# The opening of a two-layer attention and convolution backbone on 8 cores: order of its first chain, cut of its x transfers, and width of its mask matmuls

## The edit

- The 8 channel blocks of x come in transfers of 3, 3, 1 and 1 blocks in place of four of 2; engines that square a block wait for its transfer.
- The modulation sum and scale of block 0 stand between the two halves of the spread; `norm0` of block 0 and the first k matmuls stand ahead of the rows of the second pair of modulation tiles. Before, those rows came first.
- The k weight tile (`u == 0`) is ordered among the loads behind the first pair of modulation tiles, where before it came first. ScalarE still copies its high half after the root. VectorE makes its low half inside `norm0` of block 0, behind the scaling of the first part; before, behind the reciprocal. TensorE waits for the high half before its first k matmul and for the low half before its second.
- The two masked sides of a head are added by one matmul with 2 x 128 columns in place of two with 128.

```diff
--- before.py
+++ after.py
@@ -13,7 +13,6 @@
 import numpy as np
 from concourse import mybir
 from contextlib import ExitStack
-from itertools import product
 
 F32 = mybir.dt.float32
 F32R = mybir.dt.float32r
@@ -69,8 +68,8 @@
 MORE = 2 * WS
 BANKS = 4
 EARLY = 8
-XCHUNKS = 4
-XK = KT // XCHUNKS
+CHUNKS = ((0, 3), (3, 6), (6, 7), (7, 8))
+XCHUNKS = len(CHUNKS)
 GROUPS, ROWS = 4, 32
 PART = KEYS // 2 // GROUPS
 MID = 5
@@ -267,15 +266,18 @@
                 def rows_at(j):
                     return [("row", early[j], 0), ("row", early[j], 1)] if j < KT else []
 
+                def scale_at(j):
+                    return [("modsum", early[j]), ("modk", j)] if j < KT else []
+
                 def summed(j):
-                    return [("modsum", early[j]), ("modk", j), ("norm0", j)] if j < KT else []
+                    return scale_at(j) + [("norm0", j)] if j < KT else []
 
                 def first(kind, j):
                     return [("first", kind, j)]
 
                 it += [("square", j) for j in range(KT)]
-                it += [("stat", 0, 0), ("rstd", 0, 0)] + rows_at(0) + [("spread", 0), ("spread", 1)]
-                it += summed(0) + rows_at(1) + first("k", 0) + summed(1) + rows_at(2) + first("v", 0)
+                it += [("stat", 0, 0), ("rstd", 0, 0)] + rows_at(0) + [("spread", 0)]
+                it += scale_at(0) + [("spread", 1), ("norm0", 0)] + first("k", 0) + rows_at(1) + summed(1) + rows_at(2) + first("v", 0)
                 for j in range(1, KT):
                     it += summed(j + 1) + first("k", j) + rows_at(j + 2) + first("v", j) + first("q", j - 1)
                 it += first("q", KT - 1)
@@ -437,9 +439,11 @@
         at = {("row", item[1].n) if item[0] == "row" else item: n for n, item in enumerate(self.items)
               if item[0] == "norm0" or item[0] == "row" and item[2]}
         opening = [(at["row", j], at["row", j]) for j in range(WS)] + [(at["row", KT - 1], at["norm0", KT - 2])]
-        opening[0] = (self.items.index(("stat", 0, 0)), self.items.index(("rstd", 0, 0)))
         for t in self.split:
-            if t.u <= WS:
+            order = None
+            if t.u == 0:
+                after, low, order = self.items.index(("stat", 0, 0)), None, at["row", 0]
+            elif t.u <= WS:
                 after, low = opening[t.u]
             else:
                 after = self.split[t.ws_before()].ends
@@ -451,7 +455,7 @@
                     low = next(n for n in range(after + 1, len(self.items)) if self.items[n][0] in ("slot", "norm"))
             self.low_after.setdefault(low, []).append(t)
             self.split_after.setdefault(after, []).append(t)
-            t.begins = after
+            t.begins = after if order is None else order
 
         self.tiles.sort(key=lambda t: (t.begins, t.split))
         for n, t in enumerate(self.tiles):
@@ -499,6 +503,10 @@
 
     def find(self, kind, layer, i):
         return next(t for t in self.tiles if (t.kind, t.layer, t.i) == (kind, layer, i))
+
+
+def chunk_of(k):
+    return next(n for n, (a, b) in enumerate(CHUNKS) if a <= k < b)
 
 
 def norm_parts(layer):
@@ -884,7 +892,7 @@
 
             sp.dma_start(vec[:], vec_in).then_inc(vec_got, 16)
             for n in range(XCHUNKS):
-                k = slice(n * XK, (n + 1) * XK)
+                k = slice(*CHUNKS[n])
                 sp.dma_start(xs[:, k], xs_in[:, k]).then_inc(x_got[n], 16)
                 sp.dma_start(xo[:, k], xo_in[:, k]).then_inc(x_got[n], 16)
             for t in plan.tiles:
@@ -977,7 +985,7 @@
                 if kind == "square":
 
                     k = item[1]
-                    act.wait_ge(x_got[k // XK], 32)
+                    act.wait_ge(x_got[chunk_of(k)], 32)
                     to = squares(k)
                     wait(act, sq_used, k - 2)
                     act.activation(to[:, 0:STORE], xs[:, k, :], ACT.Square).then_inc(sq_ready, 1)
@@ -1328,7 +1336,7 @@
                 if kind == "square":
 
                     k = item[1]
-                    dve.wait_ge(x_got[k // XK], 32)
+                    dve.wait_ge(x_got[chunk_of(k)], 32)
                     wait(dve, sq_used, k - 2)
                     dve.tensor_tensor(squares(k)[:, STORE:KEYS], xo[:, k, :], xo[:, k, :], ALU.mult)\
                         .then_inc(sqo_ready, 1)
@@ -1356,6 +1364,8 @@
                         if k:
                             dve.wait_ge(hl_ready, norm_before(0, part, k - 1) + 1)
                         scaled(0, part, k, hf[:, part])
+                        if k == 0 and part == 0:
+                            low(plan.split[0])
                         if k == 0 and part:
                             lowered(0, part - 1, k, hf[:, part - 1])
                     for part in range(3) if k else (2,):
@@ -1734,13 +1744,15 @@
                     t = plan.find(kind, 0, 0)
                     if k == 0:
                         pe.wait_ge(acc_ready, 2)
-                        wait_split(pe, t)
+                        pe.wait_ge(w_hi, t.u + 1)
                     for n, part in enumerate(t.parts):
                         pe.wait_ge(hh_ready, norm_before(0, n, k) + 1)
                         o = src(part)
                         a, c = h_of(part), slice(part.col, part.col + part.w)
                         hi, lo = (halves(t, x)[:, k * P:(k + 1) * P] for x in range(2))
                         pe.matmul(o, hi, a[:, 0, k, c], start=(k == 0 and n < 2), stop=False, skip_group_check=True)
+                        if k == 0:
+                            wait_split(pe, t)
                         pe.matmul(o, lo, a[:, 0, k, c], start=False, stop=False, skip_group_check=True)
                         pe.wait_ge(hl_ready, norm_before(0, n, k) + 1)
                         last = pe.matmul(o, hi, a[:, 1, k, c], start=False, stop=(k == KT - 1), skip_group_check=True)
@@ -1791,10 +1803,11 @@
                             masked = st.lat and key < CTX_BLK * BLK
                             pe.matmul(o, q, kS[:, 0, g, key:key + n], start=True, stop=False)
                             last = pe.matmul(o, q, kS[:, 1, g, key:key + n], start=False, stop=not masked)
-                    for h, x in product(range(2), (0, 2)) if st.lat else ():
-                        at = st.at + h * st.W + st.place(h, x)
-                        last = pe.matmul(pS[:, at:at + BLK], ident_b[:], mask[:, 2 * (st.block - 1) + x // 2, :],
-                                         start=False, stop=x == 2)
+                    for h in range(2) if st.lat else ():
+                        at = st.at + h * st.W + st.place(h, 0)
+                        sides = pS[:, at:at + LAT].rearrange("p (x t) -> p x t", x=3)[:, 0:3:2]
+                        last = pe.matmul(sides, ident_b[:], mask[:, 2 * (st.block - 1):2 * st.block, :],
+                                         start=False, stop=True)
                     last.then_inc(scores_done, 1)
                 elif kind == "turn":
                     st = item[1]
```

## What the kernel has to compute

```python
for l in range(DEPTH):                                  # DEPTH = 2, D_MODEL = 1024
    mod_x = silu(c) @ w_mod[l] + b_mod[l]               # and mod_c from c_ctx
    shift_x, scale_x, gate_x = split(mod_x, 3)
    hx = rms_norm(x, norm_w[l]) * (1.0 + scale_x) + shift_x
    hc = rms_norm(ctx, norm_w[l]) * (1.0 + scale_c) + shift_c
    px = project(hx, w_in[l])                           # conv inputs, q, k, v, gates
    pc = project(hc, w_in[l])
    # latent queries: keys of 3 blocks, |q_pos - k_pos| <= 128, plus 256 context keys
    s_loc = jnp.where(allowed, s_loc, NEG)
    attn_x = sink_softmax(s_loc, s_ctx) @ v
    out_x = mixer_output(px, attn_x, ...)               # gated conv + attention, w_o
    ctx = ctx + gate_c * out_c                          # first layer only
    x = x + gate_x * out_x
return rms_norm(x, final_norm_w)
```

## The kernel as it stood

| | us |
|---|---|
| median of 3 runs | 686.0 (682.94 to 686.76) |
| the profiled execution: time / span of its slowest core | 677.2 / 675.4 |
| spans of the cores | 662.4 to 675.4 |
| TensorE busy | 647.3 (96%) |
| VectorE busy | 448.7 (66%) |
| ScalarE busy | 257.8 (38%) |
| chain that ended last, share of TensorE | 85% |
| TensorE busy, 0 to 23 us / 23 to 31 / 31 to 37 / 37 to 45 | 6.89 / 6.05 / 5.91 / 7.25 |
| busy share of the DMA engines, 23 to 45 us | 0.99 to 1.01 |

### Its profile

The page is one execution under the profiler, slowest core; times in us unless marked ns, Lnnn a source line. Parts: engine busy times, 40 slices in busy tenths (PEclk is TensorE's granted clock), DMA queues, the critical chain, the costliest instruction groups (busy, mean ns, idle before and its releaser), DMA issues.

```text
span 675.4 us, 14513 instructions; the slowest of 8 cores (662.4 to 675.4 us)
## 1 busy us (share of the span) xinstructions
PE 647.3 (96%) x4822; PEld 632.6 (94%) x4822; DVE 448.7 (66%) x997; ACT 257.8 (38%) x559; POOL 1.7 (0%) x11
## 2 busy tenths in 40 slices
PE   2799999999999999999999999999999999999995
PEld 0489999999999999999999999999999999999995
DVE  1377777667667677667575888978676857766222
ACT  3434744434433434444343322244224642233121
POOL 1000000000000000000000000000000000000000
PEclk9999999999999999999999999999999999888887
DMA  8995312222212222412322779962443556978941
GB/s 224 326 325 144 109 33 63 63 64 55 73 32 64 64 64 63 126 63 63 95 64 82 229 221 263 300 176 65 165 132 115 161 139 203 289 225 263 297 148 32
DMA packets 26760, 95.91 MB, mean 142 GB/s; under 512 B 2880, under 2 KB 4544, under 8 KB 26432
## 3 DMA queue, kind: packets, MB, share of 16 engines
q1 hardware_dynamic: 26544, 92.36, 45.8%
q10 hardware_dynamic: 144, 2.63, 1.2%
HBM read 94.45 MB, written 0.52 MB: 141 GB/s over the span
## 4 chain that ended last, share of the span: by engine, by line
PE 85%; DVE 6%; issue 3%; DMA 2%; ACT 1%; SPq 1%; DVEq 0%; ACTq 0%
PE pp L1640 18%; PE pp L1642 18%; PE pp L1641 18%; PE pp L1650 15%; PE pS L1807 3%; DMA raw<-wt 2%; PE pp L1817 2%; PE pp L1818 2%; PE pS L1792 2%; PE pS L1793 1%; PE pp L1743 1%; PE pS L1694 1%; PE pp L1744 1%; PE pp L1746 1%; DVE ws L1231 1%
## 5 line engine op out<-in xcount | busy, mean ns | idle before, releaser
L1640 PE MATMUL pp<-hS,ws 128*128 128x256 f32 (+2 forms) x768 | 240.0, 313 | 0.4 <-DVE hS L802 0.4
L1642 PE MATMUL pp<-hS,ws 128*128 128x256 f32 (+2 forms) x768 | 237.4, 309 | 0.0
L1641 PE MATMUL pp<-hS,ws 128*128 128x256 f32 (+2 forms) x768 | 236.8, 308 | 0.0
L1640 PEld LDWEIGHTS pp<-hS,ws 128*128 128x128 f32 x768 | 144.4, 188 | 0.7 <-issue 0.7
L1641 PEld LDWEIGHTS pp<-hS,ws 128*128 128x128 f32 x768 | 144.9, 189 | 0.0
L1642 PEld LDWEIGHTS pp<-hS,ws 128*128 128x128 f32 x768 | 144.8, 189 | 0.0
L1231 DVE TENSOR_TENSOR ws<-raw,ws 128x1024 fp32r<-128x1024 f32 x47 | 57.1, 1218 | 0.3 <-ACT ws L928 0.3
L928 ACT ACTIVATE ws<-raw 128x1024 fp32r<-128x1024 f32 x47 | 49.7, 1057 | 19.8 <-PE pp L1642 19.7
L1541 DVE TENSOR_REDUCE mx<-pS 128x2 f32<-128x1280 f32 (+1 forms) x24 | 29.4, 1223 | 30.9 <-PE pS L1796 24.6
L1093 ACT ACTIVATE tg<-pp 128x128 f32<-128x128 f32 (+2 forms) x44 | 16.6, 380 | 86.0 <-PE pp L1642 55.9
L1569 DVE TENSOR_TENSOR pt<-pS,pt 128x512 fp32r<-128x512 f32 (+1 forms) x56 | 31.4, 608 | 17.4 <-ACT pt L1149 17.4
(11 more groups left out here) (209 smaller groups left out, 1035.0 us busy)
## 6 DMA issues: line engine op xcount, KB each, us to landing
raw<-wt SPq DMA_DIRECT2D x93, 512.0 KB, 4.9
more<-wt SPq DMA_DIRECT2D x32, 512.0 KB, 7.8
mid<-wt SPq DMA_DIRECT2D x31, 512.0 KB, 6.6
early<-wt SPq DMA_DIRECT2D x8, 512.0 KB, 19.6
xs<-xs_in SPq DMA_DIRECT2D x4, 642.0 KB, 9.2
x<-xs_in ACTq DMA_DIRECT2D x1, 2568.0 KB, 15.3
silu_r<-crow_in SPq DMA_DIRECT2D x1, 1024.0 KB, 8.5
xo<-xo_in SPq DMA_DIRECT2D x4, 254.0 KB, 10.4
```

The lines of the kernel that those rows point to most:

```text
L1640: pe.matmul(o, hi, a[:, 0, k, c], start=first, stop=False)
L1641: pe.matmul(o, hi, a[:, 1, k, c], start=False, stop=False)
L1642: last = pe.matmul(o, lo, a[:, 0, k, c], start=False, stop=end)
```

## On the chip

Change in run time: +0.35%.

| | before | after |
|---|---|---|
| median of 20 runs, us | 683.24 (680.84 to 687.03) | 686.05 |
| ratio | 1 | 1.0035, 95% interval 1.0018 to 1.0052 |

The ratio is about 2.4 us more (1.2 to 3.6): inside the half per cent that the forecast called no change, and clear of zero on the slow side. It leaves out three executions of the kernel after, of 705 to 733 us, in which some cores were granted a much lower clock than the others. The forecast was +1.1 us and 687.0. The profiled executions shown of before and after differ by more (675.4 and 681.9 us for the slowest core), but their clocks differ too: those two cores were granted 0.971 and 0.943 on the mean of the run. So the openings are compared here, and not the spans.

What follows compares the result with a forecast made beforehand. TensorE was taken to bound the kernel, 647.3 of 675.4 us, with a chain through DMA and the engines pacing the opening. Terms: +1.7 - 0.6 = +1.1 us, 0.16% of the span; predicted 687.0 us, range 682.5 to 690.5.

Steps and rivals of the forecast that it cites:

- the half per cent that the forecast called no change: Whole kernel: a time within 0.5% of the kernel before, given chance 0.76; slower by more 0.12.
- v weights' low half: Opening, VectorE: 1.22 us of work, to start at 35.6 instead of 33.87, so the second block comes about 1.7 us later.
- first scaling: Opening, first block: to start near 27.5 instead of 29.61 us, since the first pair's rows end near 24.7 instead of 26.0.
- first normalised block: Opening, end of the first block's scaling: net, done about 1.4 us earlier.
- copy of the second pair's rows: Opening, ScalarE: rows start behind the first k matmuls near 32.4 and are copied near 34.4 instead of at 32.57.
- third modulation sum: Opening, TensorE, before the second k block: to move from 38.49 to about 40.2 us.
- the masks: Attention steps, TensorE: two double-width matmuls for four; 16 steps give back 0.3 to 1 us, counted as 0.6.
- the term of +1.7: Opening's net loss in the sum: second block about 1.7 us later, carried to the end of the kernel.
- The x transfers: Opening loads: the last transfer leaves one block to square instead of two, gaining about half of a 1.72 us batch.
- The other side: Delayed rows cost nothing; first block's 1.4 us, shorter squares and masks reach the end: 683 us; over 0.5% faster, chance 0.12.

## Looking back

### Why the prediction was right in its direction and too small in its size

**The main cause: the second pair's modulation rows were moved behind the first k matmuls.** These are matmuls of modulation weights (`rows_at(1)` in the diff). The prices are read on the cores with spans under 669.2 us, since the others were granted a lower clock late in the run. That move alone, made in the kernel before, costs 3.68 us (3.47 to 3.87). All else in the change is worth about 1.9 us: with it and the rows in their old place the kernel takes 661.73 us where the kernel before takes 663.62. Together, +3.68 - 1.89 = +1.8 us; the whole change, measured on the same kind of cores, gave +1.70 (1.44 to 1.94), and by the whole times of the first measurement +2.4 (1.2 to 3.6). Undoing the move alone in the kernel after thus gains 1.70 + 1.89 = 3.6 us, with the two measured on different chips, each against the kernel before on the same chip.

**The mechanism, as forecast.** The prediction said that these rows used to be computed while TensorE waited for the first scaled block; that, put behind the first k matmuls, their copy on ScalarE would come late; and that the v weights' copy and low half stand behind that copy in the queues and would delay the second block. It also had ScalarE held by the k tile before it could copy the first pair's rows: in the kernel after it waited 2.76 us for that tile, copied it at 23.68 and the rows at 24.64. In the kernel after, ScalarE waited 3.06 us for the rows before it copied them and VectorE 3.80 us before the v weights' low half; with the rows ahead again VectorE waited 0.63 us. The step from the first to the second modulation sum grew from 5.5 to 8.7 us, and fell back to 6.0. The delay then passes through VectorE, which takes up the second sum only behind the v weights' low half: on the means of eight cores the third sum starts 4.6 to 4.7 us behind the start of that low half in the kernel before, in the kernel after and in every other one that ran. The v copy itself waits for nothing that the rows produce; it waits because it stands behind them. That is read from the traces: no run put the v weights' copy ahead of the rows' copy, so how much of the 3.7 us that would save is open. The Trainium skill, Perfetto Trace Analysis, section "Tensor Engine Instruction", has ScalarE and VectorE as strict FIFOs. The trace agrees: in every kernel here the v weights' copy starts behind the rows' copy, never ahead of it.

**The steps of the opening.** The prediction had the first scaling 2.1 us earlier (27.5 for 29.61), the first normalised block 1.4 us earlier, the copy of the second pair's rows 1.8 us later, the v weights' low half and the third modulation sum 1.7 us later, and so the end 1.7 us later. These are the means of eight cores in one execution each, against the kernel before, in us:

| | forecast | changed opening with the old masks | kernel after, repeated | kernel after, first profile |
|---|---|---|---|---|
| first scaling | -2.1 | -2.0 | -2.2 | -3.1 |
| first normalised block done | -1.4 | -1.4 | -1.6 | -2.5 |
| copy of the second pair's rows | +1.8 | +2.0 | +1.7 | +0.8 |
| v weights' low half | +1.7 | +2.0 | +1.7 | +0.8 |
| third modulation sum | +1.7 | +2.0 | +1.7 | +0.8 |

The step from the first normalised block to the copy of the rows grew by 3.3 to 3.4 us in each of them, where the forecast had 3.2. What varies is how much earlier the front of the chain is. At the end the changed opening with the old masks cost +2.30 us (2.08 to 2.51), and the repeat's +1.70 with the 0.24 us of the masks added back gives 1.9. So the term of +1.7 was too small by 0.2 to 0.6.

**The term that was most wrong in proportion: the masks.** The sum took 0.6 us off for them, from a range of 0.3 to 1. Merged alone they gave 0.24 us (0.07 to 0.40). Two wide matmuls take 0.39 us where four narrow ones took 0.40: the same columns stream. With the opening at +2.3 and the masks at -0.24 the sum would have been +2.1 us for the forecast +1.1, inside the measured 1.2 to 3.6.

**The absolute number was close by luck.** The 687.0 us started from a median of 686.0 us over 3 runs. Over 20 runs the kernel before had 683.24, so the start was 2.8 us too high. The change, which was taken too small, hid a part of that: 687.0 lies 0.95 us above the measured 686.05.

**The x transfers gave nothing by themselves.** The forecast counted about half of a 1.72 us batch of squares as gained. The root does come about a microsecond earlier (21.2 us on the mean of the cores, against 22.4 with the old transfers on the same chip), but with the transfers alone recut the first modulation sum stayed at 27.88 us and the span rose by 0.37 us. In the kernel before the rows, which wait for their tiles' loads, end at 25.99 and the root's reciprocals at about 25.0, so the root is not what ends last there. How the 1.9 us divides among the transfers, the order of the loads, the place of the first modulation sum and of the k weights' low half, and the masks (0.24 of it alone) was not tried.

**The other side.** The named way to a faster kernel was that the delayed rows would cost nothing because the second block had slack. It had none: with the first modulation sum 1.9 to 3.0 us earlier, the third was still 0.8 to 2.0 us later, and the whole time rose.

### What to carry to other kernels

When a chain at the start is shortened, look at what used to run in its waits: work moved out of a wait to a place behind it can cost its own time, and it delays all that stands behind its consumer in the in-order queues of the other engines, needed or not. Here 1.4 to 1.9 us of matmuls, moved behind others that had to wait for the chain, cost 3.7 us. Shorten the chain and leave the filler in the wait: that form, with the change's other parts kept, was 1.9 us faster than the kernel before on the cores that kept their clock late in the run; its ratio by whole times, 0.9942 (0.9869 to 1.0016), does not exclude zero. Where a late fall of the clock sets the whole time, a change of a few microseconds is read on the cores that it did not reach, or at a point of the trace ahead of it.

### What the runs showed of the hardware

The clock of TensorE fell to half behind a stretch in which it was busy for more than half of the time. Core 2 of the kernel after (window in us, its length, busy time and count of TensorE, its weight loads, VectorE, ScalarE and GpSimd, granted clock, DMA share, GB/s):

```profile
32.50:39.30 6.80, 3.77 (x62) 2.92 (x54) 4.42 (x10) 3.38 (x7) 0.00 (x0) 1.00 0.98 330
39.30:42.70 3.40, 3.40 (x31) 3.12 (x34) 2.47 (x7) 0.70 (x2) 0.00 (x0) 0.51 1.00 324
```
